# Attention scores of two heads issued together from the two halves of TensorE's rows, and rotary queries padded to full rows

## The diff under test

The first and the fourth branch get one pair of functions for scores and maxima. The two maps of a head (first branch) or two neighbouring heads (fourth) are made together in two steps: the first holds query tiles 0 and 1 of both, the second tile 2 of both, and within a step consecutive matmuls alternate between rows 0 to 63 and 64 to 127 of the array. The first tile of a pair goes to a bank of the ring `pd`, which the dense products use too; VectorE frees it after its first operation. The fourth branch keeps every second pair member's weights in a new ring of two buffers. In the latent branch the rotary queries get one tile per head, zero in the rows that belong to the other head, so that their matmul contracts over 128 rows like the one before it; the tiles are cleared by a memset, and the last addition of the rotation is done in two halves.

```diff
+    def score_two(self, kind, l, p, t):
+
+
+        for part in range(2):
+            s = t + 1.1 * part
+            self.step("pe", s, "two_scores", kind, l, p, part)
+            self.step("dv", s + (0.4, 0.35)[part], "two_max", kind, l, p, part)
+            self.step("ac", s + (0.9, 0.65)[part], "two_exp", kind, l, p, part)
+
+    def score_room(self, kind, l, p):
+        return [("ps", (kind, l, p, 0), 0, 1.05), ("ps", (kind, l, p, 1), 1.1, 1.75), ("pd", ("s", kind, l, p), 0, 0.7)]
+
+    def attend_two(self, l, p, t):
+
+        one, two = pair_keys("d", l, p)
+        t = self.fit(t, *self.score_room("d", l, p), ("P", one, 0.4, 3.9), ("PD", two, 0.4, 5.0),
+                     ("st", one, 0.4, 2.7), ("st", two, 0.4, 3.1), ("PT", one, 2.9, 5.4), ("PT", two, 4.0, 5.4),
+                     ("pt", ("turn", one, 0), 2.85, 3.35), ("pt", ("turn", one, 1), 3.4, 3.9),
+                     ("pt", ("turn", two, 0), 3.95, 4.45), ("pt", ("turn", two, 1), 4.5, 5.0),
+                     ("pd", ("o", "d", l, p), 5.1, 6.1))
+        self.score_two("d", l, p, t)
         for i, key in enumerate((one, two)):
-            s = t + 1.25 * i
-            self.step("pe", s, "d_scores", l, n + i)
-            self.step("dv", s + 0.55, "d_max", l, n + i)
-            self.step("ac", s + 1.05, "d_exp", l, n + i)
-            self.step("dv", s + 1.7, "weights", "d", l, n + i)
-            self.turn(key, s + 2.4, 0.55)
-        self.step("pe", t + 4.8, "weigh_two", l, n // 2)
-        self.step("ac" if n % 4 else "dv", t + 5.35, "weighed", "d", l, n // 2)
+            self.step("dv", t + 2.2 + 0.4 * i, "weights", "d", l, 2 * p + i)
+            self.turn(key, t + 2.85 + 1.1 * i, 0.55)
+        self.step("pe", t + 5.1, "weigh_two", l, p)
...
-            one, two, key = ("a", l, h, 0), ("a", l, h, 1), ("a", l, h)
-            t = self.fit(t, ("ps", one, 0, 1.45), ("ps", two, 1.5, 2.95), ("P", one, 0.4, 5.6), ("P", two, 1.8, 4.4),
-                         ("st", one, 0.4, 4.4), ("st", two, 1.8, 4.4), ("PT", key, 4.6, 6.6),
-                         ("pt", ("turn", key, 0), 4.5, 5.0), ("pt", ("turn", key, 1), 5.05, 5.55),
-                         ("pd", ("o",) + key, 6.0, 7.0))
-            for d in range(2):
-                self.step("pe", t + 1.5 * d, "a_scores", l, h, d)
-                self.step("dv", t + 1.5 * d + 0.55, "a_max", l, h, d)
-                self.step("ac", t + 1.5 * d + 1.1, "a_exp", l, h, d)
-            self.step("dv", t + 3.3, "a_mix", l, h)
-            self.turn_weigh(key, t + 4.5)
+            (one, two), key = pair_keys("a", l, h), ("a", l, h)
+            t = self.fit(t, *self.score_room("a", l, h), ("P", one, 0.4, 5.0), ("P", two, 0.4, 3.8),
+                         ("st", one, 0.4, 3.8), ("st", two, 0.4, 3.8), ("PT", key, 4.0, 6.0),
+                         ("pt", ("turn", key, 0), 3.9, 4.4), ("pt", ("turn", key, 1), 4.45, 4.95),
+                         ("pd", ("o",) + key, 5.4, 6.4))
+            self.score_two("a", l, h, t)
+            self.step("dv", t + 2.7, "a_mix", l, h)
+            self.turn_weigh(key, t + 3.9)
...
+        self.step("dv", qu[4].end - 1.5, "c_zero", l)
...
-RINGS = {"pd": 4, "pt": 1, "ps": 1, "po": 1, "sq": 3, "acc": 2, "tv": 2, "tn": 4, "P": 3, "PT": 2, "st": 6,
+RINGS = {"pd": 4, "pt": 1, "ps": 1, "po": 1, "sq": 3, "acc": 2, "tv": 2, "tn": 4, "P": 3, "PD": 2, "PT": 2, "st": 6,
          "tb": 6, "s2": 2, "o2": 1, "wb": 4, "wc": 3, "wd": 5, "su": 4}
...
+def pair_keys(kind, l, p):
+
+    return [(kind, l, p, r) if kind == "a" else (kind, l, 2 * p + r) for r in range(2)]
+
+
+def weights_ring(key):
+    return "PD" if key[0] == "d" and key[2] % 2 else "P"
+
+
+
+SCORE_PARTS = [[(0, 0), (1, 0), (0, 1), (1, 1)], [(0, 2), (1, 2)]]
+
+
+def score_banks(engine, kind, l, p, part):
+    wide = engine.buf("ps", (kind, l, p, part))
+    banks = [wide[:, i, :] for i in range(3)]
+    return banks if part else [engine.buf("pd", ("s", kind, l, p))] + banks
...
-    def a_scores(self, l, h, d):
-        e, m = self.e, self.m
-        key = ("a", l, h, d)
-        out, rows = self.buf("ps", key), slice(64 * d, 64 * d + 64)
+    def two_scores(self, kind, l, p, part):
+        e, m = self.e, self.m
         stage = MIXER_STAGE[l]
-        for s in self.ahead(self.free("ps", key), ("out", (stage, "a_q", h)), ("out", (stage, "a_k", h)), ("a_pad", l)):
-            e.wait_ge(*s)
-        for t in range(3):
-            last = e.matmul(out[0:QT, t, 0:T1], m.AQ[rows, h, QT * t:QT * t + QT], m.AK[rows, h, :],
-                            start=True, stop=True)
-        last.then_inc(*self.up("pe_scores", ("scores", key)))
+        Q, K = (m.AQ, m.AK[:, p, :]) if kind == "a" else (m.DQ, m.DK)
+        for s in self.ahead(self.free("ps", (kind, l, p, part)), None if part else self.free("pd", ("s", kind, l, p)),
+                            ("out", (stage, kind + "_q", p)), ("out", (stage, kind + "_k", p if kind == "a" else 0)),
+                            (kind + "_pad", l)):
+            e.wait_ge(*s)
+        for (r, t), out in zip(SCORE_PARTS[part], score_banks(self, kind, l, p, part)):
+            last = e.matmul(out[0:QT, 0:T1], Q[ROWS[r], p, QT * t:QT * t + QT], K[ROWS[r], :], start=True, stop=True)
+        last.then_inc(*self.up("pe_scores", ("scores", kind, l, p, part)))
...
-            last = e.matmul(out[0:QT, t, 0:T1], m.QP[rows, h // 2, q], m.KP[rows, :], start=False, stop=True)
+            last = e.matmul(out[0:QT, t, 0:T1], m.QP[:, h, q], m.KP, start=False, stop=True)
...
+    def two_exp(self, kind, l, p, part):
+        e, m, keys = self.e, self.m, pair_keys(kind, l, p)
+        for s in self.ahead(("max", kind, l, p, part)):
+            e.wait_ge(*s)
+        for r, t in SCORE_PARTS[part]:
+            P, st = self.buf(weights_ring(keys[r]), keys[r])[0:QT, t, 0:T1], self.buf("st", keys[r])
+            a = e.activation(P, P, ACT.Exp, bias=st[0:QT, t:t + 1], scale=-1.0, accum_out=st[0:QT, 4 + t:5 + t])
+        if kind == "d" and part:
+            for r, key in enumerate(keys):
+                hd, st = d_head(2 * p + r), self.buf("st", key)
+                a = e.activation(st[0:QT, 8:11], st[0:QT, 0:3], ACT.Exp, bias=m.gain("sinks", l)[0:QT, hd:hd + 1])
+        a.then_inc(*self.up("ac_exp", *[("exp", key) for key in keys if part]))
...
+    def c_zero(self, l):
+
+        e, m = self.e, self.m
+        for s in self.ahead(("b_state", l, 3)):
+            e.wait_ge(*s)
+        e.memset(m.QP, 0.0).then_inc(*self.up("dv_small", ("c_zero", l)))
 
     def d_pad(self, l):
         e, m = self.e, self.m
-        for s in self.ahead(*branch_b_done(l)):
-            e.wait_ge(*s)
+        for s in self.ahead(*branch_b_done(l), ("scores", ("c", l, 3))):
+            e.wait_ge(*s)
+        for P in m.ring["PD"]:
+            e.memset(P[:, :, T1:TP], 0.0)
...
+    def two_max(self, kind, l, p, part):
+
+        e, m, keys = self.e, self.m, pair_keys(kind, l, p)
+        for s in self.ahead(("scores", kind, l, p, part), *[self.free(weights_ring(key), key) for key in keys],
+                            *[self.free("st", key) for key in keys], ("t" + kind, l), ("lam_dots", l)):
+            e.wait_ge(*s)
+        for (r, t), S in zip(SCORE_PARTS[part], score_banks(self, kind, l, p, part)):
+            P, st = self.buf(weights_ring(keys[r]), keys[r]), self.buf("st", keys[r])
+            if kind == "a":
+                table, top = m.TA[0:QT, 4 * r + p, QT * t:QT * t + T1], 3e38
+            else:
+                hd, a = d_head(2 * p + r), (368, 0, 96)[t]
+                table, top = m.TD[0:QT, hd, a:a + T1], m.lamv[0:QT, 8 + hd:9 + hd]
+            i = e.tensor_tensor_reduce(P[0:QT, t, 0:T1], S[0:QT, 0:T1], table, -1.0, top, ALU.add, ALU.min,
+                                       st[0:QT, t:t + 1])
+            if (r, t) == (0, 0):
+                i.then_inc(*self.up("dv_max", ("free", "pd", ("s", kind, l, p))))
+        i.then_inc(*self.up("dv_max", ("max", kind, l, p, part), ("free", "ps", (kind, l, p, part))))
...
+        for r, rows in enumerate(ROWS):
+            o = e.tensor_tensor(m.QP[rows, 2 * i + r, 0:T1], y[rows, :], x[rows, :], ALU.add)
```

More of the change, by code:

```diff
@@ L319, in turn @@
             self.step("ac" if i == 0 else "dv", t + pace * i + 0.2, "turned", key, i)
[L321 to L328, removed]
-        for i, key in enumerate((one, two)):
-            s = t + 1.25 * i
-            self.step("pe", s, "d_scores", l, n + i)
-            self.step("dv", s + 0.55, "d_max", l, n + i)
-            self.step("ac", s + 1.05, "d_exp", l, n + i)
-            self.step("dv", s + 1.7, "weights", "d", l, n + i)
-            self.turn(key, s + 2.4, 0.55)
-        self.step("pe", t + 4.8, "weigh_two", l, n // 2)
-        self.step("ac" if n % 4 else "dv", t + 5.35, "weighed", "d", l, n // 2)
+    def score_two(self, kind, l, p, t):
[4 more added lines that the diff above has]
+            self.step("ac", s + (0.9, 0.65)[part], "two_exp", kind, l, p, part)
@@ new lines, in score_room @@
```

(75 more changed lines are left out.)

## What the kernel has to compute

```python
o_a = _diff_attention(...)   # first: 4 heads, each with two score maps of width 64
o_b = _gla(...)              # second: gated linear attention
o_c = _mla(...)              # latent: 4 heads, scores below
o_d = _window_gqa(...)       # fourth: 8 query heads of width 64, 2 key heads, band and sink
...
# _mla: a part of width 128 and a rotary part of width 64
s = jnp.einsum('bqhd,bkhd->bhqk', qn, k_nope) + jnp.einsum('bqhr,bkr->bhqk', qr, k_pe)
p = jax.nn.softmax(s.astype(jnp.float32) * scale, axis=-1).astype(v.dtype)
return jnp.einsum('bhqk,bkhe->bqhe', p, v)
```

## Where the time went without the edit

| | |
|---|---|
| time, median of 3 runs | 2288.87 us (2283.87 to 2293.81) |
| profiled execution | 2288.96 us |
| its span | 2287.2 us |
| TensorE matmul busy | 2210.7 us, 97% of the span |
| VectorE busy | 1516.6 us, 66% |
| ScalarE busy | 1222.9 us, 53% |
| chain that ended last | TensorE 86%, VectorE 8%, ScalarE 4% |
| granted TensorE clock, mean | 0.988 |

### One profiled run, no edit

How to read it: one execution, slowest core, us unless ns; L and a number is a source line. 1 busy time by engine, 2 the same in 40 slices (tenths; PEclk the granted TensorE clock), 3 DMA queues, 4 the chain that set the end, 5 groups by cost and what they waited for, 6 DMA issues and landing times.

```text
span 2287.2 us, 43330 instructions
## 1 busy us (share of the span) xinstructions
PE 2210.7 (97%) x17522; PEld 2105.3 (92%) x17522; DVE 1516.6 (66%) x2606; ACT 1222.9 (53%) x2069; POOL 301.8 (13%) x285
## 2 busy tenths in 40 slices
PE   7989999899999899998999999999999999999998
PEld 7888888899988888898999999989999999989998
DVE  5666567788466666677874765667665665797664
ACT  4565454666445654556664544446444544565443
POOL 1000102200010001021001221000220221132221
PEclk9999999999999999999999999999999999999999
DMA  7333434355553335345555555434555555434553
GB/s 238 98 111 108 135 120 126 129 175 176 175 164 102 111 105 142 121 146 178 193 186 167 170 188 183 161 121 147 185 186 184 186 185 186 164 129 154 188 185 129
DMA packets 97815, 356.61 MB, mean 156 GB/s; under 512 B 10848, under 2 KB 12000, under 8 KB 97488
## 3 DMA queue, kind: packets, MB, share of 16 engines
q1 hardware_dynamic: 95328, 342.47, 46.3%
q0 software_dynamic: 2000, 10.38, 1.7%
q10 hardware_dynamic: 288, 0.99, 0.1%
HBM read 352.68 MB, written 1.12 MB: 155 GB/s over the span
## 4 chain that ended last, share of the span: by engine, by line
PE 86%; DVE 8%; ACT 4%; issue 1%; DMA 0%; SPq 0%; DVEq 0%; ACTq 0%
PE pd L1211 26%; PE pd L1217 25%; PE pd L1214 25%; DVE wlo L2067 2%; DVE xl L2077 1%; ACT whi L1634 1%; PE ps L1317 1%; PE pt L1328 1%; PE pd L1344 1%; PE ps L1290 1%; PE ps L1305 1%; DVE h L2113 1%; DVE u L2106 1%; PE ps L1304 1%; PE ps L1537 1%
## 5 line engine op out<-in xcount | busy, mean ns | idle before, releaser
L1211 PE MATMUL pd<-xh,whi 128*128 128x256 f32 (+2 forms) x3584 | 1057.2, 295 | 21.2 <-issue 10.3
L1634 ACT ACTIVATE whi<-raw 128x1024 fp32r<-128x1024 f32 x650 | 686.4, 1057 | 666.0 <-PE pd L1217 651.5
L1214 PE MATMUL pd<-xl,whi 128*128 128x256 f32 (+2 forms) x3584 | 1028.9, 287 | 11.0 <-DVE xl L2077 10.2
L1217 PE MATMUL pd<-xh,wlo 128*128 128x256 f32 (+2 forms) x3584 | 1026.8, 287 | 1.4 <-DVE wlo L2067 1.4
L2067 DVE TENSOR_TENSOR wlo<-raw,whi 128x1024 fp32r<-128x1024 f32 x650 | 807.4, 1243 | 304.2 <-ACT whi L1634 302.3
L1211 PEld LDWEIGHTS pd<-xh,whi 128*128 128x128 f32 x3584 | 685.6, 191 | 49.9 <-issue 36.2
L1214 PEld LDWEIGHTS pd<-xl,whi 128*128 128x128 f32 x3584 | 684.5, 191 | 18.4 <-DVE xl L2077 14.5
L1217 PEld LDWEIGHTS pd<-xh,wlo 128*128 128x128 f32 x3584 | 686.3, 191 | 2.6 <-DVE wlo L2067 2.4
L1217 PE MATMUL pd<-ah,wlo 128*128 128x256 f32 (+1 forms) x1056 | 298.8, 283 | 0.0
L1214 PE MATMUL pd<-al,whi 128*128 128x256 f32 (+1 forms) x1056 | 297.8, 282 | 0.0
L1211 PE MATMUL pd<-ah,whi 128*128 128x256 f32 (+1 forms) x1056 | 297.5, 282 | 0.0
(11 more groups left out here) (309 smaller groups left out, 2572.0 us busy)
## 6 DMA issues: line engine op xcount, KB each, us to landing
raw<-in_w SPq DMA_DIRECT2D x648, 512.0 KB, 3.5
TA<-scr POOLq DMA_DIRECT2D x2, 1392.0 KB, 10.7
C<-in_c POOLq DMA_DIRECT2D x1, 2432.0 KB, 11.6
TD<-scr POOLq DMA_DIRECT2D x2, 1056.0 KB, 7.8
TD<-scr POOLq DMA_DIRECT2D x2, 768.0 KB, 12.8
h<-in_h SPq DMA_DIRECT2D x4, 272.0 KB, 6.8
out<-u SPq DMA_DIRECT2D x8, 128.0 KB, 1.8
C<-in_c POOLq DMA_DIRECT2D x1, 800.0 KB, 5.2
```

The costliest lines, as they stand in the source:

```text
L1211: e.matmul(out, hi, xh, start=begin, stop=False)
L1214: e.matmul(out, hi, xl, start=False, stop=False)
L1217: last = e.matmul(out, lo, xh, start=False, stop=end)
L1634: e.activation(m.whi[c % NSPL][:, 0:n], m.raw[c % NRAW][:, 0:n], ACT.Copy).then_inc(*self.up("ac_hi", ("hi", c)))
```

## Timing with the edit

The edit saved 1.4% of the run time.

The changed kernel takes 2256.49 us (median of 4 runs, 2255.72 to 2262.20) where the kernel before takes 2288.77 us (median of 4 runs, 2283.87 to 2293.81): 32.3 us less. The ratio of the means is 0.9864, with a 95% interval of 0.9837 to 0.9891. The profiled execution has a span of 2254.8 us, 32.4 us less than before. The forecast was 2267 us with a range from 2258 us; the direction held, and the gain was 10 us larger than forecast, 1.5 us outside the range.

The account below looks back on a forecast made before the run. TensorE was taken to bound the kernel where the change acts. Overlap (16 to 20 us) and the latent branch (5 us) gave 21 to 25 us; less a few for waits, 22 us was taken: 2267 us, range 2258 to 2277.

Parts of the forecast that it names:

- TensorE bounds the kernel: Where the change acts, TensorE is busy for 97% of the span; score-step time saved comes off the end almost in full.
- The halves overlap: First and fourth branch scores: alternated matmuls on array halves run together, giving 20 us over 16 pairs, or 16 us.
- The latent branch gives 5 us: Latent branch scores: changes between 128 and 64 rows go away, 0.6 us a head, 5 us for 8 heads.
- A few us go to new waits: First steps give VectorE and ScalarE four tiles at once, dense tiles share banks with a score tile; a few us lost.
- The low weight halves: Strongest way to end slower: bursts and borrowed bank delay these or a dense tile, 29 us, 2296 us; chance of slower 0.03.

## Review

### Why the prediction was right in direction and too small in size

The main cause of the measured 32.3 us is TensorE time in the score steps. Matmuls on different halves of the array's rows run at the same time: a pair of score maps holds TensorE's queue for 1.71 us and not 3.08 us, 21.9 us for 16 pairs. With the same steps and only the order of the matmuls changed, so that the halves meet once in a pair, a pair took 2.62 us and the kernel 2272.0 us against 2256.5 us (profiled at the same granted clock, 2266.5 us against 2254.8 us). The zero rows of the latent branch give another 8.3 us in the steps; with its rotary matmul on 64 rows again the kernel took 2270.8 us. The Trainium skill, TensorEngine Tiling (Array Packing), section Key Properties, says that different tiles can execute loads and matmuls in parallel; the trace agrees, with the first records of the two maps both starting at 48.73 us.

- *TensorE bounds the kernel, so its time comes off the end almost in full.* Right. The steps give 30.2 us; up to the first use of the first mixer's merged branches the kernel is 16.7 us shorter, from there to the end of the second mixer 15.4 us, and the last 1242 us did not move.
- *The halves overlap; a pair falls from 3.08 to 1.8 us, 20 us in all, 16 us if the edges are poor.* Right, and the edges are not poor: 1.71 us, 21.9 us in all. The pace of the second block's retention scores, which alternate the halves too, was 0.55 ns a column; here it is 1.71 us for 3,264 columns, 0.52 ns.
- *The latent branch gives 5 us.* This step failed: it is the term of the sum that was mis-sized. I took 2 x 1.54 = 3.08 us as the length of twelve records of one shape, but 1.54 us is the length of a step over 64 rows between dense blocks over 128: it pays for a change of shape on leaving, and so its pace is not that of unmixed work. Twelve records over all 128 rows take 2.55 us. To the second dense record behind it a head gains 1.04 us and not 0.6 us, 8.3 us and not 5 us. The mechanism was right: with the 64-row matmuls grouped behind the others a head took 3.24 us, mixed 3.92 us, and the kernel 2264.4 us against 2270.8 us. The same page and section of the Trainium skill state that changing the tiling mode, and not just the tile, drains TensorE; the trace fits that, with 0.17 us for each change spared.
- *A few us go to new waits.* Right in size: TensorE stood idle for 79.2 us after and 76.5 us before, 2.7 us more. The small total hides larger parts that go both ways. Some of them, after (engine and line, what it waited for, us in all, times, longest):

```profile
PE pd L1242 <- ACT tb L1663: 4.8, 3, 4.4
PE pt L1347 <- DVE P L2308: 4.5, 2, 3.3
PE pd L1248 <- DVE wlo L2077: 4.2, 7, 1.0
...
PE pt L1347 <- ACT PT L1800: 1.8, 2, 1.1
...
PE pd L1363 <- DVE PT L2337: 0.9, 2, 0.4
```

and before:

```profile
PE pt L1328 <- ACT PT L1790: 4.0, 2, 2.0
...
PE pt L1328 <- DVE PT L2323: 2.9, 2, 2.0
PE pd L1358 <- DVE PT L2323: 2.4, 3, 1.6
...
PE pd L1217 <- DVE wlo L2067: 2.3, 3, 1.0
...
PE pd L1211 <- ACT tb L1644: 1.6, 3, 1.2
```

The turning of the weights and the product with the values waited for 9.3 us before and 7.2 us after; a wait of 4.5 us for the scaled weights is new in it. The low weight halves, which the forecast named as what could suffer, cost 1.9 us more. The score steps themselves waited for a maximum for 0.5 us in the whole run. With the matmuls not alternated the idle time was 75.8 us, so about 3 us of waits come with the alternation.

- *The granted clock has no term in the sum.* It was put at nothing without a reason. The mean clock was 0.988 in the profiled execution before and 0.990 in the one after, and the span times one less the clock, an estimate of what the lower level costs, is 27.4 and 22.5 us: 4.9 us less lost. This may be luck: the changed kernel's own runs took 2256 us at 0.990 and 0.991, and 2262.2 us, inside the forecast range, at 0.987. The seven runs of the kernel before that stood beside the experiments had 0.987 to 0.989. Whether the change raises the clock or the runs happened to draw a better one stays open.

Of the 10.3 us by which the gain was underestimated, 3.3 us are the latent term and 1.9 us the pairs. The clock is about 4.9 us. The waits took 2.7 us where 3 us had been allowed (the terms add to 25 us at most, and 22 us were forecast). That is 10.4 us. Two steps thus account for five of the ten, and the clock, which no step foresaw, for the other five. By stretches the account is less exact, up to about 2 us in each.

### What to carry to other kernels

A matmul that contracts over 64 rows leaves half of the array free for another one on the other half, if the two stand next to each other in the queue (here each also wrote to a bank of its own): look for independent pairs and alternate them, and read the start times of the records to see that it works. Where a short contraction stands between full ones, fill its rows with zeros or group it, so that the shape of the tile does not change at each matmul; grouping alone gave two thirds of the latent branch's gain here (5.4 of 8.3 us). When a result lies a few us from the forecast, look at the granted clock of each run before explaining the rest: here a difference of 0.003 went with 6 us between runs of one kernel. And when a pace is borrowed from another row of the profile, take it from a row whose neighbours have the shape that the change leads to, since a short step between others of another shape carries the cost of the change.

### What the runs showed of the hardware that I had not expected

Each change of shape between fp32 matmuls over 128 and over 64 rows took about 0.17 us: a latent head of twelve records took 3.92, 3.24 and 2.88 us up to the second dense record behind it, with six, two and no changes. And a single meeting of the halves hides a whole fp32 matmul with both of its records: four matmuls, three on one half and the last on the other, took 1.54 us, the same as three before. Alternated all through, only the matmuls of one half count: 0.46 us for each, whether it contracts over 64 rows or over 128, and 0.16 us more for the step, about the price of one change of shape.
